# Cross attention with its queries projected and copied out by halves of the rows

**Profiler page.** One profiled execution on the slowest core, in us unless ns is written; L12 is line 12 of the kernel. 1 busy time (PEld: TensorE's weight loads), 2 busy tenths in 40 slices (PEclk: granted clock), 3 DMA queues, 4 the chain that ended last, 5 costly groups with the idle time before them and its releaser, 6 DMA issues.

```text
span 1524.1 us, 17494 instructions
## 1 busy us (share of the span) xinstructions
PE 1315.0 (86%) x6228; PEld 1059.2 (70%) x6228; DVE 988.0 (65%) x1406; ACT 790.9 (52%) x1095; POOL 142.4 (9%) x137
## 2 busy tenths in 40 slices
PE   4999888797879999999669998978885799999990
PEld 3788655586667888888558885547764588888870
DVE  4535358723667888888573445684345788988865
ACT  3342346413425888788543224542342588888852
POOL 1000012200010000010130001220000101000002
PEclk8999988798979999999879995888996799999995
DMA  8432000104157999999673200000215599999925
GB/s 281 159 116 78 28 1 1 42 28 194 55 195 259 403 413 410 418 414 368 206 220 111 83 28 1 1 0 14 111 56 223 194 392 415 413 410 415 398 101 193
DMA packets 53136, 298.99 MB, mean 196 GB/s; under 512 B 8880, under 2 KB 11984, under 8 KB 39504
## 3 DMA queue, kind: packets, MB, share of 16 engines
q1 hardware_dynamic: 32192, 243.28, 40.7%
q0 software_dynamic: 9232, 33.98, 6.2%
q10 hardware_dynamic: 11648, 20.91, 3.6%
HBM read 274.03 MB, written 24.12 MB: 196 GB/s over the span
## 4 chain that ended last, share of the span: by engine, by line
PE 78%; DVE 12%; ACT 4%; issue 3%; POOL 1%; DMA 1%; ACTq 1%; POOLq 0%; DVEq 0%
PE bank L1461 68%; PE bank L1636 3%; DVE st L967 2%; PE bank L1795 2%; PE bank L1848 1%; PE bank L1474 1%; DVE ring_r L967 1%; DVE st L964 1%; DVE X L1446 1%; POOL work L515 1%; PE bank L1716 1%; PE bank L1660 1%; DVE hT L964 1%; DVE X L967 1%; PE bank L1626 1%
## 5 line engine op out<-in xcount | busy, mean ns | idle before, releaser
L1461 PE MATMUL bank<-ring_r,split_r 128*128 128x512 f32 (+1 forms) x2112 | 594.0, 384 | 4.0 <-DVE split_r L995 4.0
L1461 PE MATMUL bank<-split_r 128*128 128x512 f32 x1536 | 499.7, 400 | 12.8 <-DVE split_r L967 12.8
L967 DVE TENSOR_TENSOR ring_r<-ring,split_r 128x2048 fp32r<-128x2048 f32 x192 | 433.8, 2287 | 57.9 <-ACT split_r L870 57.4
L1461 PEld LDWEIGHTS bank<-ring_r,split_r 128*128 128x128 f32 x2112 | 387.7, 191 | 80.4 <-issue 3.2
L870 ACT ACTIVATE split_r<-ring 128x2048 fp32r<-128x2048 f32 x192 | 366.4, 1917 | 112.5 <-PE bank L1461 86.8
L1461 PEld LDWEIGHTS bank<-split_r 128*128 128x128 f32 x1536 | 293.5, 191 | 75.2 <-DVE split_r L967 14.4
L967 DVE TENSOR_TENSOR ring_r<-ring,ring_r 128x2048 fp32r<-128x2048 f32 (+1 forms) x28 | 59.9, 2140 | 118.8 <-ACT ring_r L683 118.7
L683 ACT ACTIVATE ring_r<-ring 128x2048 fp32r<-128x2048 f32 (+1 forms) x32 | 57.9, 1808 | 125.7 <-PE bank L1461 110.4
L573 POOL DMA_INDIRECT work<-xn_dram,lists x32 | 53.8, 1680 | 474.1 <-PE bank L1795 429.5
L967 DVE TENSOR_TENSOR split_r<-bank,split_r 128x512 fp32r<-128x512 f32 x112 | 74.6, 687 | 26.6 <-ACT split_r L875 17.7
L1461 PE MATMUL bank<-work 64*128 64x128 f32 (+3 forms) x128 | 58.6, 542 | 15.9 <-ACT work L754 12.0
(11 more groups left out here) (230 smaller groups left out, 1439.2 us busy)
## 6 DMA issues: line engine op xcount, KB each, us to landing
ring<-in_w_gate SPq DMA_DIRECT2D x32, 2048.0 KB, 9.9
ring<-in_w_up SPq DMA_DIRECT2D x32, 2048.0 KB, 9.3
ring<-in_w_down SPq DMA_DIRECT2D x32, 2048.0 KB, 10.1
ring<-in_w_in SPq DMA_DIRECT2D x10, 2048.0 KB, 9.6
y_dram<-work ACTq DMA_DIRECT2D x32, 512.0 KB, 10.4
ring<-in_w_out SPq DMA_DIRECT2D x4, 2048.0 KB, 8.6
xn_dram<-xn POOLq DMA_DIRECT2D x2, 2048.0 KB, 13.1
X<-in_x SPq DMA_DIRECT2D x4, 512.0 KB, 7.7
```

The source lines that it names most:

```text
L967: return nc.vector.tensor_tensor(o, a, b, op)
L1461: return nc.tensor.matmul(o, w, v, start=first, stop=last)
```

**Starting point.**

- median of three runs: 1523.71 us (1522.62 to 1523.75)
- the profiled execution: time: 1525.68 us
- its span: 1524.1 us
- TensorE busy: 1315.0 us, 86%
- VectorE busy: 988.0 us, 65%
- ScalarE busy: 790.9 us, 52%
- mean granted TensorE clock: 0.908 of full speed
- chain that ended last, TensorE's share: 78%, of it 68% by the matmuls of L1461

**Task.**

```python
def memory_cross_attention(h, m, w_cq, w_ck, w_cv, w_co):
    q = (h @ w_cq).reshape(B, S, CROSS_HEADS, CROSS_DIM)      # 512 x 4 x 64
    k = (m @ w_ck).reshape(B, M, CROSS_HEADS, CROSS_DIM)      # 256 x 4 x 64
    v = (m @ w_cv).reshape(B, M, CROSS_HEADS, CROSS_DIM)
    s = jnp.einsum('bqhd,bkhd->bhqk', q, k).astype(jnp.float32) * (CROSS_DIM ** -0.5)
    p = jax.nn.softmax(s, axis=-1).astype(v.dtype)
    o = jnp.einsum('bhqk,bkhd->bqhd', p, v).reshape(B, S, CROSS_WIDTH)
    return o @ w_co

x = x + mix @ w_out[l]
x = x + memory_cross_attention(rmsnorm(x, norm_cross[l]), rmsnorm(mem, norm_mem[l]), ...)
x = x + hierarchical_moe(rmsnorm(x, norm_ffn[l]), ...)
```

**Modification.** The order of the three engines in this stage changes; the instructions stay the same, but for ScalarE's copies of the queries, which become four of 256 columns instead of two of 512. TensorE transposes tiles 0 and 1, projects the queries of the first half, transposes tiles 2 and 3, does the scores of tiles 0 and 1, and then projects the queries of the second half. ScalarE evacuates tiles 0 and 1 ahead of the squares of tiles 2 and 3, and copies the second half's queries after the exponentials of tiles 0 and 1. VectorE evacuates tile 1 before it scales tile 2.

```diff
-        cq, cq_out = signal("cq", 2), signal("cq_out", 2)
+        cq, cq_out = signal("cq", 4), signal("cq_out", 4)
...
-                released[f:f + 10] = [w_lo(l, 2 * n + 1) for n in range(8)] + [cq(l, 2), co_mm(l, 8)]
+                released[f:f + 10] = [w_lo(l, 2 * n + 1) for n in range(8)] + [cq(l, 4), co_mm(l, 8)]
...
-                for t in range(T):
+                def query_half(half):
+                    r = slice(256 * half, 256 * half + 256)
+                    for j in range(2):
+                        act.wait_ge(*cq(l, 2 * half + j + 1))
+                        done(act, nc.scalar.activation(cqT[:, j, r], bank[j][:, r], ACT.Copy), cq_out)
+
+                for t in range(2):
                     act.wait_ge(*x_mix(l, 4 + t + 1))
                     norm_tile("cross", t)
-                    if t:
-                        norm_evac_tile(l, "cross", 1, t - 1, 2 * t - 1)
-                norm_evac_tile(l, "cross", 1, T - 1, 2 * T - 1)
-                for j in range(2):
-                    act.wait_ge(*cq(l, j + 1))
-                    done(act, nc.scalar.activation(cqT[:, j, :], bank[j][:, :], ACT.Copy), cq_out)
+                for t in range(2):
+                    norm_evac_tile(l, "cross", 1, t, 2 * t + 1)
+                for t in range(2, T):
+                    act.wait_ge(*x_mix(l, 4 + t + 1))
+                    norm_tile("cross", t)
+                query_half(0)
+                for t in range(2, T):
+                    norm_evac_tile(l, "cross", 1, t, 2 * t + 1)
...
                 cross_exp(0)
                 cross_exp(1)
+                query_half(1)
...
                     if n:
+                        if t == T - 1:
+                            norm_evac_tile(l, "cross", 1, 1, 2)
                         if t:
                             norm_tile(l, "cross", t - 1)
-                        if t >= 2:
-                            norm_evac_tile(l, "cross", 1, t - 2, 2 * t - 4)
+                        if t == 2:
+                            norm_evac_tile(l, "cross", 1, 0, 0)
...
-                for t in range(T - 1):
-                    cross_norm(t)
-
-
-                use(f + W_CQ)
-                w = wide(f + W_CQ, 256)
-                for half in range(2):
-                    if half:
-                        cross_norm(T - 1)
+                def queries(half):
+                    w = wide(f + W_CQ, 256)
                     pe.wait_ge(*norm_act["cross"](l, 2 * half + 2))
                     pe.wait_ge(*norm_dve["cross"](l, 2 * half + 2))
                     r = slice(256 * half, 256 * half + 256)
                     for j in range(2):
                         for c in range(C):
                             ins = mm(bank[j][:, r], w[:, c, j * P:(j + 1) * P], hT[:, c, r], c == 0, c == C - 1)
-                        if half:
-                            ins.then_inc(cq.sem, 1)
-                pe.wait_ge(*cq_out(l, 2))
+                        ins.then_inc(cq.sem, 1)
 
                 def scores(t):
                     if t >= 2:
                         pe.wait_ge(*c_exp(l, t - 1))
+                        pe.wait_ge(*cq_out(l, 4))
...
+                cross_norm(0)
+                cross_norm(1)
+                use(f + W_CQ)
+                queries(0)
+                cross_norm(2)
+                cross_norm(3)
+                pe.wait_ge(*cq_out(l, 2))
                 scores(0)
+                pe.wait_ge(*norm_act["cross"](l, 3))
+                pe.wait_ge(*norm_dve["cross"](l, 3))
                 scores(1)
+                queries(1)
```

**Estimate beforehand.** TensorE was taken to set the pace, idle four times a layer; 8.4 us earlier plus up to 1.8 us, counted as 9.5 us a layer, gave 2 x 9.5 = 19 us and 1504.7 us, range 1500.5 to 1511.5.

**After the run.** Run time went down by 1.7%.

| | before | after |
|---|---|---|
| median | 1523.16 us (1522.06 to 1523.75, 4 runs) | 1498.03 us (1497.06 to 1498.27, 4 runs) |
| ratio, 95% interval | | 0.9832 (0.9816 to 0.9847) |
| the profiled execution: time, span | 1525.68, 1524.1 us | 1497.06, 1495.4 us |
| TensorE busy | 1315.0 us | 1301.5 us |
| mean granted TensorE clock | 0.908 | 0.921 |

The change is faster by 1.7%, 25.1 us between the medians; the forecast was 1504.7 us, 19 us less, with a range down to 1500.5 us. The direction was right, the forecast gain too small, and the time lies outside the range. The profiled execution of before was 2.5 us slower than the median (1525.68 us), so the two traces differ by 28.6 us and the medians by 25.1.

What follows compares the result with a forecast made beforehand.

Steps and rivals of the forecast that it cites:

- the lengths charged for the rows of the new order: Cross-attention stage, TensorE: first-half queries 8 us, transposes about 1.05 us each, scores 2.0, second-half queries 7.2; probabilities' transposes 8.4 us earlier.
- a discount for ScalarE: Cross-attention stage: ScalarE's later order may keep some of the gain back, so 9.5 us a layer was counted.
- nothing at all for the stretches behind the stage: Router and experts: nothing there starts by anything other than this chain; the sum held only 2 x 9.5 us.
- What bounds the stage: Cross-attention stage: TensorE sets the pace but idles 4.04, 1.29, 0.75 and 3.38 us a layer; products fill these gaps.
- When the first half starts: Layer 0's first-half queries: with tile 1 evacuated directly after tile 0, they start at about 349.0 us instead of 353.1.
- Behind the wait for the first exponentials: Transposes of probabilities take 1.07 us instead of 1.97, scores behind them gain as much: up to 1.8 us more.
- The other side: Expert stages: denser TensorE work lowers the granted clock, 2% of about 1040 us costs 21 us, giving 1526 us; slower: 0.02.

**Why the gain was larger than predicted.**

The main cause of the measured 25.1 us (1523.16 to 1498.03 us) is that TensorE's idle time in the cross-attention stage of each layer was filled with products that were there anyway, and that the lower clock which followed that idle time went with it: 22.7 us lie in the two stages by the traces, 11.0 in layer 0 and 11.7 in layer 1. In layer 0 the idle time fell from 9.46 us (4.04, 1.29, 0.75 and 3.38) to 2.50 (1.61 and 0.89), which is 7.0 us, and rows with the same work got shorter by 4.6 us: the queries of the first half of the rows from 8.12 to 7.14, the transposes of tiles 2 and 3 from 2.83 to 1.92, and the three groups behind the wait for the first exponentials from 1.97 to 1.04, 2.08 to 1.14 and 1.97 to 1.09 us. Layer 0 then lost 0.7 us in the products for the next layer's keys (9.43 us instead of 8.71, with 0.50 granted in their first 4 us instead of 0.60).

The forecast was 19 us, 9.5 a layer. Three of its steps were too small: the lengths charged for the rows of the new order, a discount for ScalarE, and nothing at all for the stretches behind the stage. The first two came to 4.2 us in the two layers; 0.7 us of that was lost again in the key products of layer 0, which leaves all but 0.2 us of the 3.7 us by which the stages' 22.7 us exceed 19. Those 22.7 us alone would have given 1523.16 - 22.7 = 1500.5 us, the lower end of the stated range; the other 2.4 us lie elsewhere.

Point by point:

- **What bounds the stage.** The prediction said that TensorE sets the pace and waits four times a layer, and that the change fills those waits. Right, but for 1.61 and 0.89 us that are left. With only the front part of the change (first half projected early) the kernel took 1512.5 us, with only the back part (second half behind the scores) 1503.5 us, beside 1526.1 us before; in the traces the two shorten the stages by 8.4 and 14.9 us, and the whole change by 22.7.
- **When the first half starts.** Forecast was an earlier start by 4.1 us, since ScalarE evacuates tile 1 directly after tile 0. In the trace it was 4.0 us, counted from the stage's first transposes. With ScalarE's old order put back into the changed kernel the idle stretch was 3.35 us instead of 1.61 and each stage 3.4 us longer, at 1504.5 us.
- **How long the rows of the new order take: the term that was mis-sized.** The prediction charged 8 us for the first half's queries, their old length, although its own new start left an idle stretch of about 1.5 us in place of the old 4.04; it priced the higher clock only behind the wait for the first exponentials. They took 7.14 us, and the next row starts 6.98 us after them, 1.0 us less than charged. With the old order kept and the idle stretches filled with useless matmuls they took 7.07 us, so it is the idle stretch and its clock, not the order. From start to start the transposes of tiles 2 and 3 took 1.84 us instead of the 2.1 charged, and the scores and the second half 8.94 instead of 9.2. The transposes of the probabilities so began 9.8 us earlier instead of 8.4: 1.4 us a layer more.
- **Behind the wait for the first exponentials (3.38 us before).** The prediction allowed up to 1.8 us for transposes and scores at the higher clock. Three groups gave 2.75 us, of which a wait of 0.89 us for the exponentials of tile 2 took part back: 1.9 us net, about as allowed. But it then took 0.7 us off for a ScalarE that might hold things up, and counted 9.5 us instead of its own 10.2. ScalarE's copies of the second half ran in time (the last from 366.38 to 366.77 us, while TensorE transposed from 366.12 to 367.09), and the discount had no row behind it. The two together, 1.4 and 0.7 us, are the 2.1 us by which layer 1's 11.7 exceeds 9.5, to 0.1 us; in layer 0 the 0.7 us lost in the key products comes off, and 1.5 is left.
- **What lies behind the stage.** That nothing behind starts by anything other than this chain was borne out: the stretches between the ones named here kept their lengths to 0.2 us. But the prediction put the gain of what lies behind at nothing, and its time was not the same. In the traces the stretch from the experts of layer 0 to the mixer's output projection in layer 1 took 577.0 us instead of 580.0, and the last experts to the end 334.0 instead of 336.4, by a higher granted clock (0.84 against 0.62 in a stretch of the mixer). The old lengths came again in a second profile of the old kernel and with the old order whose waits were filled; the five kernels with a changed order had 576.7 to 578.4 and 333.8 to 334.1 us. So it goes with the order in eight profiles, one execution each, but with some useless matmuls put ahead the first stretch grew by 1.4 us. Its mechanism stays open. Between the medians it can be 25.1 - 22.7 = 2.4 us, which is close to the noise: by the interval of the ratio the whole gain is 23.3 to 28.0 us.
- **The other side.** The feared lower clock in the expert stages did not come: 305 us of layer 0's experts had 0.97 granted before and after, and the mean over the kernel rose from 0.908 to 0.921. The 20 us of unbroken work in the new stage ran at 1.00.

The clock's part was measured by itself: the old order with two of its idle stretches filled by matmuls of no use took 1517.7 us beside 1526.1 (ratio 0.9946, 0.9925 to 0.9968), and each stage was 3.5 us shorter. That is nearly a third of the stage's 11.4 us.

The Trainium skill, page "TensorE: Matmul & The Clock Gate", section "HAM oscillation — how this bites in real kernels", tells of a kernel whose waits between groups of matmuls throttled the clock, so that every group began at half rate, and advises restructuring the loop so that TensorE stays busy. The traces here agree: the first half's queries took 8.12 us with an idle stretch of 4.04 us just before the transposes ahead of them, and 7.14 behind one of 1.61.

**What to carry to other kernels.**

Price an idle stretch of TensorE at its length plus what the rows behind it lose to the lower clock, here 4.6 us in layer 0 on top of 7.0 us of waits, and lay out a new order with the durations of the higher clock where the stretch is gone or short (1.61 us was short enough here, 3.35 us was not). Look for work already in the stage that fits into each wait: half of a projection (7.2 us) behind the first scores hid the whole wait for the first exponentials (3.38 us); 0.89 us came up later, for those of tile 2. A discount for "something may hold it up" needs a row as much as a gain does.

**What the runs showed of the hardware.**

- An idle stretch of 1.61 us ahead of the 32 products left the clock at 1.00 (7.14 us for the products); one of 3.35 us at the same place brought them to 8.83 us, with 0.64 granted in their first 4 us.
- Useless matmuls in the wait were enough to keep the clock up: 1.09 us for the transposes behind them instead of 1.97, and 1.00 granted where it had been 0.53.
- The last expert's 24 products took 7.35 us at 0.79 before and 5.74 us at 1.00 after, behind the same idle stretch of 1.97 us in both; the state of the clock there depends on more than the stretch just before.
